# Retention, pooling and residual blocks: 216 TensorE transposes replaced by VectorE transposes of 32x32 blocks across partition groups

## What was changed

The 64 transposes of the heads' outputs, the 64 of q and k, the 64 of the pooling groups and the 24 of three quarters of the residual leave TensorE. In their place VectorE runs `turn`: sixteen transposes, each of which takes 32 partitions with 2 x 4 blocks of 32 columns and puts the turned blocks on one of the four groups of 32 partitions of an SBUF tile. The sixteen are spread over four slots, four behind the split of each. The two splits read that tile where they read PSUM before, in slots 5 or 7 (group outputs: slots 0 and 5 of what follows), ScalarE's copy of q and k is gone, and in the first head the scores move from slot 20 to 21. The last quarter of the residual and the second block keep TensorE's transposes.

```diff
@@ -104,6 +104,10 @@
         def sb(stack, name, shape, dt=F32):
             return stack.enter_context(nc.sbuf_tensor(name, shape, dt))
 
+
+        def by_channel(v):
+
+            return v.rearrange("p (c n) -> p c n", c=QT)
 
         raw = sb(outer, "raw", [P, RING, KPC, NB])
         whi = sb(outer, "whi", [P, RING, KPC, NB], F32R)
...
@@ -163,6 +168,10 @@
             with ExitStack() as r:
                 row = sb(r, "row", [P, DM])
                 junk = sb(r, "junk", [P, 2, NT, NB])
+            o_turned = by_channel(roped[:].rearrange("p t a h n -> p (t a h n)"))
+            h_turned = by_channel(junk[:, 1].rearrange("p t n -> p (t n)"))
+            flat_roped = roped[:].rearrange("p t a h n -> p t (a h n)")
+            flat_qkT = qkT[:].rearrange("p a h n -> p (a h) n")
         with ExitStack() as s:
             oaH = sb(s, "oaH", [P, 16, SEQ], F32R)
             oaL = sb(s, "oaL", [P, 16, SEQ], F32R)
...
@@ -549,15 +558,16 @@
                 act.wait_ge(multiplied, q * RING + (j + 1))
                 nc.scalar.copy(whi[:, s], raw[:, s]).then_inc(hi_done, 1)
 
-            def t_split_hi(use, dst, kt, scale, bank=6):
+            def t_split_hi(use, dst, kt, scale, bank=6, turned=None):
 
                 for c in range(QT):
                     act.wait_ge(t_ps, use * 2 + (c // 2 + 1))
+                    piece = half(bank, c) if turned is None else turned[:, c]
                     to = dst[:, bass.ds(kt + c, 1), :].rearrange("p a n -> p (a n)")
                     if scale is None:
-                        nc.scalar.copy(to, half(bank, c)).then_inc(t_hi, 1)
+                        nc.scalar.copy(to, piece).then_inc(t_hi, 1)
                     else:
-                        nc.scalar.activation(to, half(bank, c), ACT.Copy,
+                        nc.scalar.activation(to, piece, ACT.Copy,
                                              scale=cols[:, bass.ds(scale(c), 1)]).then_inc(t_hi, 1)
 
             def squares(use, b, src, to):
@@ -597,7 +607,7 @@
 
 
             def head_tail(i):
-                t_split_hi(i + T_R, oH, i * QT, lambda c: i * QT + (C_GN + c))
+                t_split_hi(i + T_R, oH, i * QT, lambda c: i * QT + (C_GN + c), turned=o_turned)
 
             def head(i, first):
                 q = i * (R_PER // RING) + R_AT // RING
@@ -610,17 +620,13 @@
                     if first and 10 <= j < 12:
                         for b in (2 * j - 20, 2 * j - 19):
                             squares(M_N1, b, quarter(H, b), XS[:, :, b * NB:(b + 1) * NB])
-                    if not first and j == (3 if i == 1 else 1):
+                    if not first and j == 5:
                         head_tail(i - 1)
-                    if j == (18 if first else 11):
-                        act.wait_ge(qkT_ps, i + 1)
-                        nc.scalar.copy(qkT[:].rearrange("p a h n -> p (a h n)"),
-                                       PS[:, 6:8].rearrange("p b n -> p (b n)")).then_inc(qkT_sb, 1)
                     if j == (19 if first else 15):
                         done(act, q, j)
                         act.wait_ge(row_rstd, M_N1 + 1)
                         by_token(vH, 2, ACT.Copy, M_N1, v_sb)
-                    if j == (21 if first else 16):
+                    if j == (22 if first else 16):
                         act.wait_ge(sT_sb, i * 3 + 1)
                         nc.scalar.copy(sTH[:], sT).then_inc(v_sb, 1)
                 done(act, q, R_PER - 1)
@@ -634,10 +640,10 @@
                 q = (RO_AT + b * K32) // RING
                 for j in range(K32):
                     split_hi(q, j + RING)
-                    if b == 0 and j == 1:
+                    if b == 0 and j == 5:
                         head_tail(R_N - 1)
-                    if b and j == 2:
-                        t_split_hi(T_N2 + b - 1, aH, 4 * (b - 1), lambda c: C_PN + 4 * (b - 1) + c)
+                    if b and j == 7:
+                        t_split_hi(T_N2 + b - 1, aH, 4 * (b - 1), lambda c: C_PN + 4 * (b - 1) + c, turned=h_turned)
                 act.wait_ge(h_out, 2 + b + 1)
                 squares(M_N2, b, quarter(H, b), junk[:, 0])
 
@@ -646,11 +652,10 @@
                 q = i * (P_PER // RING) + P_AT // RING
                 for j in range(P_PER):
                     split_hi(q, j + RING)
-                    if j == 1:
-                        if first:
-                            t_split_hi(T_N2 + 3, aH, 12, lambda c: C_PN + 12 + c)
-                        else:
-                            group_tail(i - 1, 1)
+                    if first and j == 1:
+                        t_split_hi(T_N2 + 3, aH, 12, lambda c: C_PN + 12 + c)
+                    if not first and j in (0, 5):
+                        group_tail(i - 1, j // 5)
                     if j in (7, 15):
                         done(act, q, j)
                         b = j // 8
...
@@ -936,16 +940,26 @@
                 dve.wait_ge(hi_done, q * RING + (j + 1))
                 nc.vector.tensor_tensor(wlo[:, s], raw[:, s], whi[:, s].bitcast(F32), ALU.subtract).then_inc(lo_done, 1)
 
-            def t_split_lo(use, hi, lo, kt, scale, bank=6):
+            def turn(src, to, steps):
+
+                for n in steps:
+                    i, q = divmod(n, 4)
+                    taken = src[i * BLK:(i + 1) * BLK].rearrange("p t (c q r) -> p t c q r", q=4, r=BLK)[:, :, :, q]
+                    put = to[q * BLK:(q + 1) * BLK].rearrange("p c (t i m) -> p t c i m", t=NT, i=4)[:, :, :, i]
+                    ins = nc.vector.transpose(put, taken)
+                return ins
+
+            def t_split_lo(use, hi, lo, kt, scale, bank=6, turned=None):
 
                 for c in range(QT):
                     dve.wait_ge(t_hi, use * QT + (c // 2 * 2 + 2))
+                    piece = half(bank, c) if turned is None else turned[:, c]
                     h = hi[:, bass.ds(kt + c, 1), :].rearrange("p a n -> p (a n)").bitcast(F32)
                     to = lo[:, bass.ds(kt + c, 1), :].rearrange("p a n -> p (a n)")
                     if scale is None:
-                        nc.vector.tensor_tensor(to, half(bank, c), h, ALU.subtract).then_inc(t_lo, 1)
+                        nc.vector.tensor_tensor(to, piece, h, ALU.subtract).then_inc(t_lo, 1)
                     else:
-                        nc.vector.scalar_tensor_tensor(out=to, in0=half(bank, c), scalar=cols[:, bass.ds(scale(c), 1)],
+                        nc.vector.scalar_tensor_tensor(out=to, in0=piece, scalar=cols[:, bass.ds(scale(c), 1)],
                                                        in1=h, op0=ALU.mult, op1=ALU.subtract).then_inc(t_lo, 1)
 
             def row_total(use):
@@ -976,8 +990,16 @@
                 split_lo(0, j)
 
 
-            def head_tail(i):
-                t_split_lo(i + T_R, oH, oL, i * QT, lambda c: i * QT + (C_GN + c))
+            def turn_head(i, j):
+
+                if j == 0:
+                    dve.wait_ge(oz_sb, i + 1)
+                if j < 4:
+                    ins = turn(oR, o_turned, range(4 * j, 4 * j + 4))
+                    if j == 3:
+                        ins.then_inc(t_ps, 2)
+                if j == 5:
+                    t_split_lo(i + T_R, oH, oL, i * QT, lambda c: i * QT + (C_GN + c), turned=o_turned)
 
             def rope(i):
 
@@ -1024,13 +1046,23 @@
                         for t in range(NT):
                             ins = nc.vector.tensor_scalar(rot[:, :, t], rot[:, :, t], rstd[:, M_N1, t:t + 1], None, ALU.mult)
                         ins.then_inc(rot_scaled, 1)
-                    if not first and j == (3 if i == 1 else 1):
-                        head_tail(i - 1)
+                    if not first:
+                        turn_head(i - 1, j)
                     if j == (15 if first else 7):
                         dve.wait_ge(rot_scaled, 1)
                         done(dve, q, j)
                         rope(i)
-                    if j == (20 if first else 15):
+                    turning = range(16, 20) if first else range(8, 12)
+                    if j in turning:
+                        if j == turning[0]:
+                            dve.wait_ge(rope_done, i * 2 + 2)
+                            if i:
+                                dve.wait_ge(sT_ps, i)
+                        n = turning.index(j)
+                        ins = turn(flat_roped, flat_qkT, range(4 * n, 4 * n + 4))
+                        if n == 3:
+                            ins.then_inc(qkT_sb, 1)
+                    if j == (21 if first else 15):
                         if first:
                             dve.wait_ge(mask_in, 64)
                         dve.wait_ge(sT_ps, i + 1)
...
@@ -1078,20 +1116,38 @@
 
 
             def group_tail(i, w):
-                t_split_lo(i * 2 + (T_P + w), oH, oL, i * 8 + 4 * w, lambda c: i * 8 + (C_PS + 4 * w + c))
+                t_split_lo(i * 2 + (T_P + w), oH, oL, i * 8 + 4 * w, lambda c: i * 8 + (C_PS + 4 * w + c),
```

(99 more changed lines are left out.)

## The computation

```python
def retention_layer(x, g_norm, w_in, gn, w_out):
    p = rms_norm(x, g_norm) @ w_in                      # 2048 -> 12288
    q, k, v, z = jnp.split(p, ...)
    q, k = rope(q), rope(k) * RET_HEAD_QK ** -0.5       # 8 heads of 256
    o = chunkwise_retention(q, k, v)                    # 8 heads of 512
    o = ((o - mu) * lax.rsqrt(var + EPS)) * gn * silu(z)
    return o @ w_out                                    # 4096 -> 2048

def pooling_layer(x, g_norm, w_in, w_grp, b_grp, scale, w_out):
    u, z = jnp.split(rms_norm(x, g_norm) @ w_in, [POOL_WIDTH], axis=-1)
    mix = einsum('bsgc,gcd->bsgd', pooled(u) - u, w_grp) + b_grp   # 4 groups of 1024
    return (mix * scale * silu(z)) @ w_out              # 4096 -> 2048

h = x + retention_layer(x, ...)
h = h + pooling_layer(h, ...)
```

## The kernel as it stood

| what | before |
|---|---|
| time, median of 3 runs (lowest to highest) | 2694.25 us (2693.39 to 2694.47) |
| profiled execution: time / span | 2693.67 us / 2690.8 us |
| mean granted TensorE clock | 0.998 |
| PE busy | 2665.1 us (99%) |
| PEld busy | 2317.3 us (86%) |
| VectorE (DVE) busy | 1705.6 us (63%) |
| ScalarE (ACT) busy | 1242.4 us (46%) |
| chain that ended last | PE 96%, DVE 2%, ACT 1% |
| VectorE split of a chunk, L937, 899 times | mean 1226 ns |
| ScalarE split of a chunk, L550, 899 times | mean 1054 ns |
| VectorE rope operations, L990, L991, L993, 16 times each | mean 688, 682, 693 ns |

### Its profile

One profiled execution on the slowest core, in us unless ns is written; L12 is line 12 of the kernel. 1 busy time (PEld: TensorE's weight loads), 2 busy tenths in 40 slices (PEclk: granted clock), 3 DMA queues, 4 the chain that ended last, 5 costly groups with the idle time before them and its releaser, 6 DMA issues.

```text
span 2690.8 us, 38846 instructions
## 1 busy us (share of the span) xinstructions
PE 2665.1 (99%) x14738; PEld 2317.3 (86%) x14738; DVE 1705.6 (63%) x2270; ACT 1242.4 (46%) x1477; POOL 160.8 (6%) x329
## 2 busy tenths in 40 slices
PE   9999999999999999999989999999999999999998
PEld 7888888888888888888879999999998999878887
DVE  5655555555455454555456676675889898766565
ACT  5444444444444444444445545454434444364453
POOL 0000000000000000000011240422000000000000
PEclk9999999999999999999999999999999999999999
DMA  8555555555555555556654554544555555555654
GB/s 303 175 180 180 179 177 181 176 180 188 193 192 191 189 191 193 191 188 204 195 161 155 164 175 155 185 159 162 186 188 196 183 192 187 169 184 190 228 173 156
DMA packets 151886, 497.46 MB, mean 185 GB/s; under 512 B 28752, under 2 KB 29488, under 8 KB 151344
## 3 DMA queue, kind: packets, MB, share of 16 engines
q1 hardware_dynamic: 149456, 486.18, 54.7%
q0 software_dynamic: 2272, 9.04, 1.1%
HBM read 491.99 MB, written 3.16 MB: 184 GB/s over the span
## 4 chain that ended last, share of the span: by engine, by line
PE 96%; DVE 2%; ACT 1%; issue 0%; DMA 0%; POOL 0%; SPq 0%; ACTq 0%; POOLq 0%; DVEq 0%
PE PS L1608 23%; PE PS L1610 23%; PE PS L1609 23%; PE PS L1633 7%; PE PS L1635 6%; PE PS L1636 6%; PE PS L1797 2%; PE PS L1644 1%; PE PS L1804 1%; ACT whi L550 0%; DVE wlo L937 0%; PE PS L1813 0%; DMA raw<-in_stream 0%; PE PS L1691 0%; PE PS L1697 0%
## 5 line engine op out<-in xcount | busy, mean ns | idle before, releaser
L937 DVE TENSOR_TENSOR wlo<-raw,whi 128x1024 fp32r<-128x1024 f32 x899 | 1099.7, 1226 | 940.5 <-ACT whi L550 934.6
L550 ACT CAST whi<-raw 128x1024 fp32r<-128x1024 f32 x899 | 945.4, 1054 | 1351.3 <-PE PS L1610 1008.0
L1608 PE MATMUL PS<-whi,aH 128*128 128x512 f32 x1776 | 695.5, 392 | 4.4 <-DVE wlo L937 2.7
L1610 PE MATMUL PS<-whi,aL 128*128 128x512 f32 x1776 | 691.4, 389 | 0.0
L1609 PE MATMUL PS<-wlo,aH 128*128 128x512 f32 x1776 | 691.3, 389 | 0.0
L1633 PE MATMUL PS<-aH,whi 128*128 128x256 f32 x1536 | 439.2, 286 | 0.3 <-DVE aL L948 0.3
L1635 PE MATMUL PS<-aL,whi 128*128 128x256 f32 x1536 | 434.4, 283 | 0.0
L1636 PE MATMUL PS<-aH,wlo 128*128 128x256 f32 x1536 | 434.4, 283 | 0.0
L1608 PEld LDWEIGHTS PS<-whi,aH 128*128 128x128 f32 x1776 | 333.5, 188 | 74.5 <-issue 2.7
L1610 PEld LDWEIGHTS PS<-whi,aL 128*128 128x128 f32 x1776 | 333.4, 188 | 69.9
L1609 PEld LDWEIGHTS PS<-wlo,aH 128*128 128x128 f32 x1776 | 333.6, 188 | 67.4
(11 more groups left out here) (313 smaller groups left out, 2215.5 us busy)
## 6 DMA issues: line engine op xcount, KB each, us to landing
raw<-in_stream SPq DMA_DIRECT2D x899, 512.0 KB, 3.3
xT<-in_xT SPq DMA_DIRECT2D x8, 256.0 KB, 6.1
H<-in_x SPq DMA_DIRECT2D x4, 512.0 KB, 9.4
pB<-in_pool_b POOLq DMA_DIRECT2D x4, 512.0 KB, 3.9
iT<-diag_in SPq DMA_DIRECT2D x16, 128.0 KB, 2.8
bg<-in_b_gate POOLq DMA_DIRECT2D x8, 256.0 KB, 4.1
out<-eb SPq DMA_DIRECT2D x8, 256.0 KB, 2.3
dmask<-in_dmask SPq DMA_DIRECT2D x4, 384.0 KB, 5.8
```

The costliest lines, as they stand in the source:

```text
L550: nc.scalar.copy(whi[:, s], raw[:, s]).then_inc(hi_done, 1)
L937: nc.vector.tensor_tensor(wlo[:, s], raw[:, s], whi[:, s].bitcast(F32), ALU.subtract).then_inc(lo_done, 1)
L1608: mm(out, hi[:, kt + k, tok], whi[:, s, k], start=kt + k == 0, stop=False)
L1610: ins = mm(out, lo[:, kt + k, tok], whi[:, s, k], start=False, stop=last and k == KPC - 1)
```

## On the chip

Run time stayed within half a per cent, down by 0.41%.

| | before | after |
|---|---|---|
| time, median of 6 runs each (lowest to highest) | 2693.83 us (2693.35 to 2694.47) | 2682.72 us (2680.73 to 2684.68) |
| ratio after / before, 95% interval | | 0.9959 [0.9946, 0.9971] |
| span of the profiled execution | 2690.8 us | 2680.7 us |
| mean granted clock | 0.998 | 0.997 |

What follows compares the result with a forecast made beforehand. TensorE was taken to set the end (busy 99% of the span, 96% of the chain); 2694.25 - 23.8 for removed transposes + 1 for the first head = 2671.5 us, range 2667 to 2684.

Steps and rivals of the forecast that it cites:

- The price of what was taken away: On TensorE, 27 groups of eight transposes at 0.79 + 0.09 = 0.88 us each; 23.8 us leave the critical path.
- it fits: On VectorE, rope's 2.6 us and the turning's at most 1.6 us stay within about 6.1 us of slack.
- this slack: How far VectorE may fall behind with a ring of four: 3 x 2.8 - 1.05 - 1.23 = 6.1 us.
- the lag that rope leaves: Six rope operations on VectorE ahead of the turning use about 2.6 us of the slack.
- the prediction's 0.31 to 0.48 us for a transpose: Each of 432 new VectorE transposes of 32 x 256 elements; 134 to 207 us in all, into idle time.
- The term for the first head: In the first head scores follow the turning after only two slots: 1 to 2 us once, taken as 1 us.
- expected nothing from the clock: Over the whole kernel the mean granted clock is 0.998, so no effect was expected either way.

Runs made afterwards that it cites:

- the set of nine: The unchanged kernel before, run again beside the follow-up experiments: median of 9 runs 2692.94 us (2691.49 to 2696.26).

## Review

### Why only half of the forecast gain came

The direction was right, and the gain was 11.1 us instead of 22.75. The main cause is VectorE: at the four places where one pooling group ends and the next begins, the new transposes put it so far behind that TensorE waited for weight chunks and lost 9.6 us. A late start of the scores in the first head lost 4.4 us more. The measured time lies inside the range (2667 to 2684 us) near its slow end, but the prediction named no loss at the pooling groups, so that the range covers it is luck.

**The price of what was taken away was right.** The prediction counted 27 groups of eight TensorE transposes at 0.88 us, 23.8 us in all. From head 2 to head 8, with two groups each, the product of scores and values came 1.79 us earlier with each head, 0.89 a group. No run shows that the transposes on VectorE slow TensorE by being there: 432 of them lie under TensorE's work, and where VectorE delivers in time the whole price is gained.

**The step that failed is "it fits".** VectorE has to deliver the low part of each weight chunk before TensorE wants it, and the ring of four slots lets it fall behind by some us first; the prediction put this slack at 6.1 us. It set one turning (sixteen transposes on VectorE for eight on TensorE, four in each of four slots) against that slack, behind the lag that rope leaves, 2.6 + 1.6 us, and found room. That holds for heads 2 to 8. It took the same for every turning, and the pooling groups are different: their two halves of 512 columns come out four slots apart, each with an addition and a multiply of together 2.65 us on VectorE (843.27 to 845.92), so the second turning starts on top of the backlog of the first. This is the main cause: 9.6 of the 14.0 us that the trace shows lost. In the 32.36 us from the split ahead of the first half's addition to the end of the second turning, VectorE was busy for 31.40 us in the changed kernel; in a stretch of the kernel before that begins at the same split and is as long it was busy for 22.13:

```profile
842.10:874.46 32.36, 31.17 (x135) 24.83 (x135) 31.40 (x51) 12.02 (x14) 0.56 (x1) 1.00 0.47 154
```

```profile
854.52:886.88 32.36, 32.36 (x152) 26.94 (x152) 22.13 (x26) 14.55 (x20) 0.56 (x1) 1.00 0.58 190
```

(The first is of the kernel after, the second of the kernel before; the columns are the stretch, then busy us and count of PE, PEld, DVE, ACT and POOL, granted clock, DMA share, GB/s.) The kernel before has 32.4 - 22.1 = 10.2 us free there, and the two turnings bring 32 x 0.436 = 14.0 us, 3.7 us too many.

What decides is the deadline inside this stretch. From the split at 842.13 us, the last one with idle time of VectorE ahead of it, to the split for chunk 5 of the next group at 865.27 us, VectorE runs without a pause: six splits (7.4 us), two additions with their multiplies (5.3), twenty transposes (8.9) and the split of the first turned half (1.6), 23.1 us in all. TensorE takes 6 x 2.72 = 16.3 us for six chunks, so VectorE is 6.8 us behind. In step with TensorE the split would have ended at 859.7 us, and TensorE wanted it at 865.27: the slack is 5.6 us, near the 6.1 of the prediction, and the chunk came 1.2 us late. The next three are late as well, since a slot of a split and four transposes takes VectorE 3.06 us. With the prediction's 0.31 to 0.48 us for a transpose, the same sum from the work that the kernel before has there puts VectorE 4.2 to 7.6 us behind, so it would have shown the danger. VectorE's share over the whole span, 63%, hides it.

With the second half of each pooling group put back on TensorE the kernel took 2675.86 us instead of 2682.72, although TensorE had 32 transposes more; its stalls at the four boundaries were gone, and over the pooling layer it gained 3.8 us on the kernel before where the changed kernel lost 2.5. With the same transposes left on VectorE but spread over six slots instead of four, the second turning and the split behind it begun one slot later, it took 2676.91 us, and 2.3 us instead of 9.6 were lost over the pooling layer. So it is when the work stands there, more than how much of it there is.

**The term for the first head was too small, and the clock was left out of it.** The prediction took 1 us for q and k coming late once, out of 1 to 2 us, and expected nothing from the clock. In the trace TensorE stood idle for 2.11 us, then ran for some 3 us at the lower clock level (matmuls 0.43 instead of 0.23 us apart, the granted clock 0.57 over 4 us), and waited 0.18 us more for the scores: 4.4 us in all. The turning there begins only behind rope, at 61.34 us, and takes four slots of 3.06 us; its last four transposes end at 72.29, and TensorE was ready for the scores at 70.08. How much of this the clock made can be read from the execution with half of each pooling group back on TensorE, whose first head is the same: there TensorE waited 2.10 us, the clock stayed at 1.00, and from the fifth chunk to the product of scores and values 2.7 us were lost instead of 4.3. So the wait cost 2.7 us and the lower clock 1.6. With q and k of that head back on TensorE the clock stayed at 1.00, and that product started 0.09 us ahead of the kernel before instead of 3.49 us behind.

**Together.** With the spread halves and the first head's q and k on TensorE the kernel took 2671.89 us, 21.05 us under the kernel before. Nearly all of the forecast gain of 22.75 us is there with 26 of the 27 groups moved, when the transposes stand where VectorE has room for them.

**What a transpose costs on VectorE.** 32 partitions with 256 elements took 425 to 442 ns whatever group of 32 partitions they were read from and written to. The Trainium skill, in "Vector Engine (DVE) Microarchitecture Reference", section "The reshape front-end and per-opcode configuration", says of operations on up to 32 partitions that "Cross-quadrant moves are free"; the trace agrees, by that narrow spread over all sixteen pairs of groups. The Trainium skill, in "VectorE: DVE Perf Modes", section "Rules for kernel authors", would leave a 128x128 transpose to TensorE where it may land in PSUM: the measurement differs for heads 2 to 8, where moving a group off the bound engine is worth 0.89 us, and agrees at the pooling boundaries only against four transposes in a slot. With the second half of each pooling group back on TensorE the pooling layer gained 3.8 us on the kernel before; with all of it on VectorE and the second half spread over six slots it gained 4.8 us.

### What to carry to other kernels

When work is moved to an engine that is free on average, add it up at the place where most of that engine's other work comes together, from the last moment at which the engine is idle to the next deadline, and carry the backlog of one piece into the next. Idle time printed beside a stalled matmul understates the stall: take the distance between starts, and follow it until the distance is back to normal. A short wait of TensorE can cost more than itself, since the clock behind it may be lower: here a wait of 2.1 us cost 4.3 us in one execution and 2.7 in another, with the clock as the difference.

### What was not expected of the hardware

The same wait of 2.1 us in the first head was followed by different clocks in different executions. From 69 to 84 us the granted clock was 0.89 in the kernel after, 0.89 in the kernel with the spread halves, and 1.00 in the kernel with one half on TensorE, where matmuls kept to 0.23 us:

```profile
69.00:84.00 15.00, 12.71 (x50) 9.83 (x49) 10.67 (x15) 4.72 (x6) 0.00 (x0) 0.89 0.50 172
69.00:84.00 15.00, 12.69 (x50) 9.95 (x49) 11.33 (x17) 4.55 (x6) 0.00 (x0) 0.89 0.46 153
69.00:84.00 15.00, 12.70 (x57) 9.93 (x56) 11.66 (x19) 4.72 (x6) 0.40 (x2) 1.00 0.57 188
```

The code up to there is the same in all three. A wait of 2.1 to 2.6 us among the first chunks was likewise followed by the lower clock in the kernel with the spread halves (0.84 from 9 to 20 us) and not in the kernel after or the one with the first head back on TensorE (1.00). Whether this makes the spread of the times is not shown: the six runs of the changed kernel lie 4.0 us apart, but those of the kernel before, which has no wait in the first head, lie 1.1 apart in one set of six and 4.8 in the set of nine.
